# The own tokens' convolution in the own projections, and a new order at the head of the own mixers

**Profiler page.** The page is one execution under the profiler, slowest core; times in us unless marked ns, Lnnn a source line. Parts: engine busy times, 40 slices in busy tenths (PEclk is TensorE's granted clock), DMA queues, the critical chain, the costliest instruction groups (busy, mean ns, idle before and its releaser), DMA issues. The chain is left out here.

```text
span 1409.9 us, 45999 instructions; the slowest of 8 cores (1397.9 to 1409.9 us)
## 1 busy us (share of the span) xinstructions
PE 1200.5 (85%) x20753; PEld 1041.9 (74%) x20753; DVE 615.8 (44%) x1357; ACT 477.4 (34%) x994; POOL 301.7 (21%) x301
## 2 busy tenths in 40 slices
PE   3789899999999999999999997999655683696397
PEld 3679889889999999999999995676535562473165
DVE  3754455345345354354353213310785234461363
ACT  4643433442433333333333203221441103262342
POOL 0143034124133131231241000100632021012200
PEclk9899999899999999999999999999765555595699
DMA  8402111111201202102102144430000016174231
GB/s 225 150 33 62 33 60 35 61 33 33 77 18 62 62 19 77 47 33 77 48 33 65 36 131 104 138 120 2 7 3 6 4 48 165 63 238 124 74 112 60
DMA packets 74721, 97.80 MB, mean 69 GB/s; under 512 B 11079, under 2 KB 62549, under 8 KB 74390
## 3 DMA queue, kind: packets, MB, share of 16 engines
q1 hardware_dynamic: 71008, 89.46, 21.9%
q0 software_dynamic: 2208, 5.03, 1.0%
q10 hardware_dynamic: 1310, 0.37, 0.1%
HBM read 79.91 MB, written 15.49 MB: 68 GB/s over the span
## 5 line engine op out<-in xcount | busy, mean ns | idle before, releaser
L1496 PE MATMUL p_pj<-p_w_high,p_x_high 128*128 128x264 f32 (+3 forms) x704 | 221.6, 315 | 1.4 <-DVE p_w_low L1893 1.4
L1496 PE MATMUL p_pj<-p_x_high,p_w_high 128*128 128x256 f32 x672 | 202.2, 301 | 22.8 <-DVE p_w_low L1893 22.3
L1496 PE MATMUL p_pj<-p_w_low,p_x_high 128*128 128x264 f32 (+3 forms) x704 | 204.6, 291 | 0.1
L1496 PE MATMUL p_pj<-p_w_high,p_x_low 128*128 128x264 f32 (+3 forms) x704 | 204.3, 290 | 0.0
L1496 PE MATMUL p_pj<-p_x_high,p_w_low 128*128 128x256 f32 x672 | 190.4, 283 | 0.0
L1496 PE MATMUL p_pj<-p_x_low,p_w_high 128*128 128x256 f32 x672 | 190.1, 283 | 0.0
L1496 PEld LDWEIGHTS p_pj<-p_x_high,p_w_high 128*128 128x128 f32 x672 | 128.2, 191 | 26.3 <-issue 22.5
L1496 PEld LDWEIGHTS p_pj<-p_w_high,p_x_high 128*128 128x128 f32 (+1 forms) x704 | 133.4, 189 | 10.5 <-DVE p_w_low L1893 0.9
L1496 PEld LDWEIGHTS p_pj<-p_w_low,p_x_high 128*128 128x128 f32 (+1 forms) x704 | 133.8, 190 | 3.3
L1496 PEld LDWEIGHTS p_pj<-p_w_high,p_x_low 128*128 128x128 f32 (+1 forms) x704 | 133.9, 190 | 3.0 <-issue 0.2
L1496 PEld LDWEIGHTS p_pj<-p_x_low,p_w_high 128*128 128x128 f32 x672 | 128.5, 191 | 0.6
(11 more groups left out here) (577 smaller groups left out, 2443.1 us busy)
## 6 DMA issues: line engine op xcount, KB each, us to landing
p_x_raw<-in_x_fm SPq DMA_DIRECT2D x32, 512.0 KB, 7.2
p_x_rows<-in_x_rows SPq DMA_DIRECT2D x16, 1024.0 KB
work<-in_w_in SPq DMA_DIRECT2D x8, 1024.0 KB, 10.7
work<-in_w_in SPq DMA_DIRECT2D x12, 512.0 KB, 6.9
att_rows<-p_rows SPq DMA_DIRECT2D x20, 256.0 KB, 4.0
wo<-in_w_out SPq DMA_DIRECT2D x4, 1024.0 KB
c_kT<-att_rows SPq DMA_DIRECT2D x10, 256.0 KB, 6.7
work<-in_x_fm SPq DMA_DIRECT2D x2, 1024.0 KB, 12.6
```

The costliest lines, as they stand in the source:

```text
L1496: last = mm(out, lhs[a], rhs[b], start=start and n == 0, stop=stop and n == 2)
```

**Starting point.**

| what | before |
|---|---|
| time, median of 3 runs | 1414.57 us (1410.94 to 1483.92) |
| time of the profiled execution | 1411.68 us |
| its span, slowest core (core 3) | 1409.9 us, cores 1397.9 to 1409.9 us |
| mean granted TensorE clock, cores | 0.883 to 0.895 |
| PE busy over the span | 1200.5 us (85%) |
| DVE / ACT / POOL busy | 615.8 / 477.4 / 301.7 us |
| 940 to 992 us (projection): PE / DVE busy, PE clock | 48.35 / 0.00 us, 1.00 |
| 1010 to 1025 us (mixers' head): PE / DVE / ACT / POOL busy, clock | 9.08 / 14.93 / 11.58 / 7.56 us, 0.70 |
| 1025 to 1040 us: the same | 8.59 / 11.74 / 8.24 / 4.42 us, 0.62 |

**Task.**

```python
p = h @ w_in                                    # h = rms(x) * w
# B, gated delta rule: a causal convolution of 4 taps over 768 channels, then SiLU
conv = sum(xcf[:, tap:tap + l] * cw[tap] for tap in range(CONV_W))
conv = jax.nn.silu(conv)
q, k, v = jnp.split(conv, 3, axis=-1)
q = _l2norm(heads(q)) * (B_DK ** -0.5)
k = _l2norm(heads(k))
beta = sigmoid(beta_raw)
g = -exp(a_log) * softplus(a_raw + dt_bias)
o, s_new = _gated_delta_chunked(q, k, v, g, beta, s0)
# C, gated linear recurrence: log of the forget gate, its sums, keys 1 - f, q = silu(q)
# D, causal means over windows 2/4/8/16, a linear map per group, a scale
y = einsum('blgc,gcd->blgd', pooled, pool_w) * pool_scale * silu(gate)
```

**Modification.**

1. `project_own` convolves its channels itself, all 24 operations on VectorE: k and v after the weights of the last group are split, q when the leading columns are there. The results go to `io["work"]` buffers.
2. The last group does its extra rows first; the transposes that make the leading columns and the stored last rows follow behind that unit, in banks of their own.
3. The loads of `own_kv`, `own_z` and `own_i` are issued after the second group's weights, ahead of the third's.
4. The stores wait less at the end: `pool_p` is not waited for in this stage.
5. `own_mixers` has no convolution. ScalarE's tanh of q and k comes right after the gates; SiLU ahead of the sums' operand on VectorE; the key transposes ahead of the pooling weights' matmuls and the turned `kt`; the tanh of the output gates in the middle of the levels.

```diff
+def own_convolved(io):
+    qk = io["work"][3][:, 0:4 * OWN].rearrange("p (n t) -> p n t", n=4)
+    v = io["work"][1][:, 2 * OWN:4 * OWN].rearrange("p (n t) -> p n t", n=2)
+    return [qk[:, n, :] for n in range(4)] + [v[:, n, :] for n in range(2)]
 # project_own
-        units = [u for g in range(len(groups)) for u in [v for v in units if v[0] == g] + [(g, None)]]
+        last = len(groups) - 1
+        units = [u for g in range(len(groups)) for u in
+                 [(g, None)] * (g == last) + [v for v in units if v[0] == g] + [(g, None)] * (g < last)]
+        HALO_AFTER = ends[2]
 # sync
             for n in range(2, 2 * len(groups)):
                 sp.wait_ge(w_low, HALF * (n - 1))
                 fetch_half_group(nc.sync, io, n)
+                if n == 3:
+                    sp.dma_start(own_fm[:, FM_KV:FM_CQ, :], io["own_kv"]).then_inc(early, 16)
+                    sp.dma_start(own_rows[:, :, 0:F_W], by_tile("own_z")).then_inc(early, 16)
+                    sp.dma_start(own_rows[:, :, R_CI:R_CI + BW], by_tile("own_i")).then_inc(early, 16)
 # gpsimd
+                if n == HALO_AFTER + 1:
+                    pool.wait_ge(halo_taken, 3)
+                    pool.dma_start(io["conv_p"], last_rows[:, :]).then_inc(conv_out, 16)
...
-            pool.wait_ge(stored, 32)
+            pool.wait_ge(conv_out, 16)
 # tensor: the 12 transposes that stood behind the loop are now last_channels()
             for n in range(len(units)):
                 project(n)
+                if n == HALO_AFTER:
+                    last_channels()
 # vector
+            for blocks in ((2, 3, 4, 5), (0, 1)):
+                if 0 in blocks:
+                    dve.wait_ge(dve_taken, sum(by_dve(n) for n in range(len(units))))
+                    dve.wait_ge(halo_taken, 1)
+                for tap in range(CONV):
+                    if tap:
+                        dve.wait_ge(convolved, taken)
+                    for n in blocks:
+                        src, wk = own_fm[:, n, tap:tap + OWN], convw[:, n, tap:tap + 1]
+                        ins = (nc.vector.scalar_tensor_tensor(out[n], src, wk, out[n], ALU.mult, ALU.add) if tap else
+                               nc.vector.tensor_scalar(out[n], src, wk, None, ALU.mult))
+                        ins.then_inc(convolved, 1)
+                        taken += 1
 # own_mixers, tensor: after the pooling's first matmuls, G and suffix
             need(pe, "pT_ready", NT)
-            (the pooling weights' matmuls, the turned kt, the sums)
             need(pe, "silu_qk")
-            need(pe, "kcT_ready")
-            need(pe, "yD_ready")
             (keys turned, queries turned)
+            (the sums; then, after squares_ready, the turned kt -> kcT_ps)
             (gram 0, R, gram 1)
+            need(pe, "kcT_ready")
+            (the pooling weights' matmuls -> poolw_ps)
             need(pe, "silu_v")
+            need(pe, "yD_ready")
             (values turned -> turn_ps)
 # scalar
-            need(act, "lk_ready")
-            done(do(kt[:, :, :], kt[:, :, :], ACT.Exp), "kt_ready")
+            done(do(kvc[:, 0:4, :], cv_qk, ACT.Tanh), "tanh_qk")
             (pT copies, G, tanh of cq)
-            (tanh of the three gates, kcT copy, yD copy, tanh of cv)
+            done(do(kvc[:, 4:6, :], cv_v, ACT.Tanh), "tanh_v")
             nc.scalar.preload_act_table_set("natural_log_exp_and_others")
+            need(act, "lk_ready")
+            done(do(kt[:, :, :], kt[:, :, :], ACT.Exp), "kt_ready")
             (squares of keys and queries)
+            (kcT copy ahead of c_decay(0); yD copy after the two decays, ahead of c_decay(1))
...
+                if k == 2:
+                    (tanh of the three gates)
+                    nc.scalar.preload_act_table_set("natural_log_exp_and_others")
 # vector
-            conv(0) ahead of, conv(1..3) behind the gates' steps
+            silu_qk ahead of kx
 # gpsimd
-            out = cv[:, 4:6, :]
-            for tap in range(CONV): two tensor_tensor each
```

More of the change, by code:

```diff
@@ L2213, in project_own @@
         last_rows = sb("last_rows", [CONV - 1, 3 * BW])
-        halo_bank = ctx.enter_context(nc.psum_tensor("a_halo", [P, 512], F32))
+        halo_bank, *last_bank = [ctx.enter_context(nc.psum_tensor(f"a_{n}", [P, 512], F32))
+                                 for n in ("halo", "last0", "last1")]
         pj = [ctx.enter_context(nc.psum_tensor(f"a_pj{n}", [P, 512], F32)) for n in range(RING)]
@@ L2234, in project_own @@
         act_taken, dve_taken = semaphore("act_taken"), semaphore("dve_taken")
+        conv_out, convolved, taps_ready = (semaphore(n) for n in ("conv_out", "convolved", "taps_ready"))
         halo_ps, halo_taken, early = semaphore("halo_ps"), semaphore("halo_taken"), semaphore("early")
@@ L2276, in _ @@
                 .then_inc(loads, 16)
+            by_tile = lambda name: io[name].rearrange("(t p) n -> p t n", p=P)
             for n in range(2, 2 * len(groups)):
@@ L2314, in _ @@
                     n_att += 1
+            wait_taken(pool, len(units) - 1)
             pool.dma_start(io["pool_p"], own_rows[P - PMAX + 1:P, NT - 1, R_DX:R_DX + BW]).then_inc(stored, 16)
-            pool.wait_ge(halo_taken, 3)
-            pool.dma_start(io["conv_p"], last_rows[:, :]).then_inc(stored, 16)
             for sem in att_out:
@@ L2350, in project, with last_channels @@
                 last.then_inc(pj_ps, 1)
+            def last_channels():
+                wait_taken(pe, units.index((1, None)))
+                pe.wait_ge(dve_taken, sum(by_dve(n) for n in range(len(units))))
+                pe.wait_ge(early, 48)
+                pe.wait_ge(loads, 32)
+                for n in range(FM_KV):
+                    cols = slice(OWN_GROUP + n * P, OWN_GROUP + (n + 1) * P)
+                    last = nc.tensor.transpose(halo_bank[:, n * EXTRA:(n + 1) * EXTRA], extra[:, cols], ident[0:EXTRA, 0:EXTRA])
+                last.then_inc(halo_ps, 1)
+                for n in range(3 * BW // P):
+                    last = nc.tensor.transpose(last_bank[n // 4][0:CONV - 1, n % 4 * P:(n % 4 + 1) * P],
+                                               own_fm[:, n, OWN:OWN + FM_LEAD], ident[:, :])
+                last.then_inc(halo_ps, 1)
             for n in range(len(units)):
                 project(n)
[L2356 to L2368, removed]
+                if n == HALO_AFTER:
+                    last_channels()
         @block.scalar
@@ L2422, in _ @@
                     high_weights(2 * g + 5)
[L2423 to L2428, removed]
+                if n == HALO_AFTER:
+                    act.wait_ge(halo_ps, 1)
+                    halo = halo_bank[:, 0:FM_KV * EXTRA].rearrange("p (n t) -> p n t", t=EXTRA)
+                    do(own_fm[:, 0:FM_KV, 0:FM_LEAD], halo[:, :, EXTRA - FM_LEAD:], ACT.Copy).then_inc(halo_taken, 1)
+                    act.wait_ge(halo_ps, 2)
+                    do(last_rows[:, 0:512], last_bank[0][0:CONV - 1, :], ACT.Copy).then_inc(halo_taken, 1)
+                    do(last_rows[:, 512:], last_bank[1][0:CONV - 1, 0:3 * BW - 512], ACT.Copy).then_inc(halo_taken, 1)
         @block.vector
@@ L2476, in _ @@
                     low_weights(2 * g + 5)
+            constants, out, taken = io["own_constants"], own_convolved(io), 0
+            convw = constants.convw
+            dve.wait_ge(constants.loads, 16 * constants.n_loads)
+            nc.vector.tensor_scalar(convw[:, :, :], convw[:, :, :], 0.5, None, ALU.mult).then_inc(taps_ready, 1)
+            dve.wait_ge(taps_ready, 1)
+            dve.wait_ge(early, 48)
+            for blocks in ((2, 3, 4, 5), (0, 1)):
[11 more added lines that the diff above has]
+                        taken += 1
         program.close()
@@ L2515, in sb @@
             return ctx.enter_context(nc.sbuf_tensor(f"o_{name}", shape, F32))
+        io["own_constants"] = self
         self.io, self.loads = io, io["own_loads"]
@@ L2579, in own_mixers @@
         acc, tmp = sb("acc", [P, 2, PAIRS * CHUNK]), sb("tmp", [P, 2, PAIRS * CHUNK])
-        cv, kvc = sb("cv", [P, 6, OWN]), sb("kvc", [P, 6, OWN])
-        squares = cv[:, 0:4, :]
+        squares, kvc = sb("squares", [P, 4, OWN]), sb("kvc", [P, 6, OWN])
+        cv_qk = io["work"][3][:, 0:4 * OWN].rearrange("p (n t) -> p n t", n=4)
+        cv_v = io["work"][1][:, 2 * OWN:4 * OWN].rearrange("p (n t) -> p n t", n=2)
         gates, lns = sb("gates", [P, 2, OWN_UNITS]), sb("lns", [P, 2, OWN_UNITS])
@@ L2593, in own_mixers @@
         vb, r = sb("vb", [P, NT, 2, 2, D]), sb("r", [P, NT, 2, 2, D])
-        cv_tap = vb[:, :, :, :, :].rearrange("p t o a d -> p (t o a d)").rearrange("p (n t) -> p n t", n=2)
         kbgT = sb("kbgT", [P, PAIRS, P])
@@ L2627, in own_mixers @@
             pT_ready poolw_ps yD_ready G_ps G_ready suffix_ps kx_ready kg_ready kcT_ps kcT_ready gate_tanh
-            gates_done gates_weighted qc_tanh qc_ready conv_qk conv_v tanh_qk tanh_v silu_qk silu_v squares_ready keys_ps queries_ps lengths_ready
```

(44 more changed lines are left out.)

**Effect.** Faster: a run takes 1.0% less time than it did.

The changed kernel took 1398.86 us (median, 1397.66 at the lowest) against 1415.95 us for the kernel before (one run more than in the table above). The ratio to the kernel before is 0.9899, with a 95% interval from 0.9868 to 0.993: 14 us less (10 to 19), a clear gain of 1.0%. The ratio is taken over the fast runs alone, as one run of each kernel (1483.92 and 1431.47 us) fell in a slower state of the chip. The profiled execution took 1397.66 us.

The account below looks back on a forecast made before the run. The prediction took TensorE to bound the projection and a VectorE, ScalarE and TensorE chain the head of the own mixers. Its terms, -15 + 5.5 - 2.5, gave 12 us less: 1401 us, with 1393 to 1411 holding 8 times in 10.

Parts of the forecast that it names:

- The convolution goes into idle time of VectorE: Projection stage: the 24 taps go where VectorE idles for 56.16 us, about 0.68 us each, 16 us in all, hidden.
- The squares come 15 us earlier: Head of the own mixers: ScalarE takes the tanh straight after the gates, so the keys' squares start about 15 us earlier.
- The 32 matmuls of the pooling weights and their copy, in their new place ahead of the turned values, give back 5 to 6 us: Own mixers: 4.99 us of matmuls and a copy of about 1 us delay the values VectorE needs for the inverse.
- The projection's end gives 2.5 us, as the sample rows and their halo move one unit forward and the last stores' wait is lost: End of the projection: about 2.5 us less, from losing the last stores' wait as 24 sample rows and halo move forward.
- The early loads cost nothing: Projection: loads ahead of the third group's weights count nothing, as those weights are needed some 30 us after their fetch.
- The strongest way to the other side: Loads hold third-group weights up to 12 us; TensorE's low clock in the mixers' head eats most gain: about 1420 us.
- Later stages shift: Stages behind the changed part: they should simply shift, with no gain or loss of their own counted.
- the give-back: Own mixers: the new order's loss from pooling-weight matmuls and their copy ahead of the turned values, 5.5 us in the sum.

**Why the gain came, and where the prediction was off.**

The kernel took 1398.86 us instead of 1415.95 us; the forecast was 12 us less, 1401 us.

The main cause: before the change, two chains of nearly the same length held back the squares of the delta rule's keys, and the change cuts both. One was VectorE's convolution, whose last tap ended 29.9 us after the start of the mixers (12 taps from 1012.44 us to 1024.39 us on core 3, where the mixers start at 994.48 us). The other was ScalarE's program order, in which the tanh of q and k stood behind the copy of the pooling's result. The timeline of ScalarE before the change, core 3:

```profile
1023.28 1.01 ACT L2953 ACTIVATE own_rows<-o_T 128x1024 f32<-128x1024 f32 x1
1024.43 1.91 ACT L2955 ACTIVATE o_kvc<-o_cv 128x2048 f32<-128x2048 f32 x1
```

The copy ends at 1024.29 us, the last tap at 1024.39 us, and the tanh starts at 1024.43 us. On five of the eight cores the tanh starts within 0.1 us of the last tap's end; on the other three it starts 1.7 to 1.9 us behind it, so that there ScalarE's order was the longer chain.

Cutting the first alone (convolution moved, mixers in their old order, beside the projection's changes) made the squares 3.1 us earlier and left the total within its noise; cutting the second alone (mixers in the new order, convolution still in them) made them 1.0 us later, as ScalarE waited 21.00 us with everything behind it for the taps, and the kernel took 1.0016 of the time. With both cut the squares came 16.2 us earlier and the recurrence 13.3 us, and the kernel took 0.9899 of the time.

The steps of the prediction:

- *The convolution goes into idle time of VectorE.* Right: 15.2 us of taps against 16 forecast, and 21.41 us of idle time still behind them. With the convolution left out of the projections the mixers start 99.75 us after the first query unit, with it 99.74 us.
- *The squares come 15 us earlier.* 16.2 us measured, and the new order runs as forecast, with the tanh of q and k right after the gates (997.10 us, behind one table load). But the forecast named the convolution alone as what held the squares back. With the convolution moved and nothing else in the mixers changed they came only 3.1 us earlier; the forecast's price holds for the two changes together, which it did not take apart.
- *The 32 matmuls of the pooling weights and their copy, in their new place ahead of the turned values, give back 5 to 6 us.* At the point it named, the first product with the turned values, 6.0 us were given back (14.05 us from the logs instead of 8.07). But it was taken for the price at the end, and that was mis-sized: between the logs and the first level of the inverse only 2.3 us remain (27.0 against 24.8 us). With these matmuls and their copy left out of the changed kernel, the first product came 6.5 us earlier, the first level 4.8 us and the recurrence 3.4 us. So the place costs 3.4 us at the recurrence. The forecast did not see that GpSimd's masks wait for these matmuls too, and now run while VectorE waits. Before, VectorE's two products beside them took 3.38 us; now they take 1.28 us. The timelines of VectorE before (core 3) and after (core 4), and of GpSimd after:

```profile
1046.59 3.38 DVE L3102 TENSOR_TENSOR o_Ml<-o_Ml,work 128x512 f32<-128x512 f32 x2
```

```profile
1035.73 1.28 DVE L3129 TENSOR_TENSOR o_Ml<-o_Ml,work 128x512 f32<-128x512 f32 x2
```

```profile
1028.58 6.21 POOL L3294 TENSOR_TENSOR o_Am<-work,o_masks 128x512 f32<-128x512 f32 x5 [2.77 <-PE o_T L2845]
```

GpSimd's five masks end at 1034.79 us, VectorE's products begin at 1035.73 us. This returns 1.9 us in the median of the cores. Another 1.3 us return in the first step of the inverse on TensorE, from VectorE's transpose ahead of it to ScalarE's copy behind it (5.03 us before, 3.69 us after, medians); why, no run shows.

- *The projection's end gives 2.5 us, as the sample rows and their halo move one unit forward and the last stores' wait is lost.* 2.0 us measured, and 2.0 us too with this part of the change alone. The rows move to the head of the last group, four units forward. On core 3 before and core 4 after, the stretch from the last projection matmul to the start of the mixers shrinks by 3.0 us (7.2 to 4.2), and the projections in front of it take 1.0 us more, with the transposes now between two units (8 of them, as the trace has it, not 12). How much of the 3.0 us is the store's wait, and how much the transposes, no run separates.
- *The early loads cost nothing.* Right: the third group's weights are split 12.40 us behind the first query unit, before 12.41 us.
- *The strongest way to the other side: these loads hold the weights up by as much as 12 us, and TensorE stays at the low clock level through the busier head of the mixers.* The first half did not happen. The second did in part: the recurrence starts 101.98 us after the start of the mixers on the core where the higher level came first, and 106.67 and 108.41 us on the two where it came last (before, the cores lay from 117.40 to 120.71 us). That is up to 3.1 us behind the median of 105.33 us, not most of the gain.
- *Later stages shift.* Right: 295.1 us from the recurrence to the end before, 295.7 us after.

Summed at the recurrence: -16.2 to the squares, +2.9 given back behind them and -2.0 from the projection's end, so -15.3 us, where the forecast had -15 + 5.5 - 2.5 = -12 us and the measured times say -14 us (10 to 19 less). The mis-sized term is the give-back, 2.6 of the 3.3 us by which the sums differ. The forecast of 1401 us does not say from which time its 12 us go off: from the median of 1414.57 us they give 1402.6 us, from the profiled 1411.68 us 1399.7 us.

One view shows why VectorE's taps in the old place cost more than their own time. Before, the first four taps took 7.06 us beside GpSimd's share of the convolution; in the projections the four that answer them take 1.68 us. The step behind them, on the logs of the gates, took 2.94 us beside GpSimd and takes 1.26 us after the change. The timelines of VectorE and of GpSimd before the change, core 3:

```profile
1004.24 2.94 DVE L3049 SCALAR_TENSOR_TENSOR o_ls<-own_rows,o_lab 128x1056 f32<-128x1056 f32 x1
```

```profile
1004.11 1.96 POOL L3250 TENSOR_TENSOR o_vb<-own_fm,o_convw 128x1024 f32<-128x1024 f32 x1
1006.15 3.25 POOL L3253 TENSOR_TENSOR o_cv<-o_cv,o_vb 128x1024 f32<-128x1024 f32 x1
```

The Trainium skill, page "SBUF — State Buffer", section "SBUF: two separate sides", says that VectorE and GpSimd share one pair of ports to SBUF, and that whichever first starts an instruction that needs the pair holds it for the whole of that instruction. The trace agrees in direction: with GpSimd idle the same 1056-column step takes 1.26 us, beside GpSimd's operations of 1.96 and 3.25 us it took 2.94 us. That it is this pair, and not another cause, no run here separates.

**What to carry to other kernels.**

When two chains end at the same place, the trace need not name both: the tanh at 1024.43 us stands right behind its engine's own copy, with no wait before it, though the last tap that it needs had ended only 0.04 us before. Cutting one such chain then looks nearly worthless: here the one gained 3.2 us at the recurrence, the other cost 3.0 us, and the two together gained 13.4 us. So build each half alone and both together before a half is dropped. Work that was moved out of a stage paid in full here only when the engine that uses its result did not stand behind something else in its own program order. A step moved off one path onto another should be priced at the next join behind it, not where it lands: here the pooling weights' matmuls cost 6.5 us at the landing, 4.8 us at the first level of the inverse and 3.4 us at the recurrence.

**What the hardware showed that was not expected.**

After the change the head of the mixers runs at TensorE's pace, and that pace differs from core to core. In every core the pooling's matmuls start at the low level (1.2 GHz of 2.4), 7.1 us after the last matmul of the projections. When the higher level came differed: on core 6 it was 4.4 us after the first pooling matmul, on core 4 behind all of them. The timeline of TensorE after the change on core 6:

```profile
988.49 0.67 PE L2779 MATMUL o_T<-o_pool_step,own_rows 128*64 128x128 f32 x2
...
989.11 0.41 PE L2779 MATMUL o_T<-o_pool_step,own_rows 128*64 128x128 f32 x2
...
993.07 2.05 PE L2791 MATMUL o_K<-o_masks,o_ls 128*128 128x128 f32 x16
```

The two matmuls of a row take 0.67 us and, from 989.11 us, 0.41 us. The granted clock in windows of 4 us (columns: window, its length, PE busy and count, clock, DMA share, GB/s), core 6 and then core 4:

```profile
992.00:996.00 4.00, 4.00 (x29) 1.00 0.00 0
996.00:1000.00 4.00, 3.44 (x26) 1.00 0.00 0
```

```profile
996.00:1000.00 4.00, 4.00 (x26) 0.50 0.00 0
1000.00:1004.00 4.00, 4.00 (x20) 0.50 0.00 0
1004.00:1008.00 4.00, 4.00 (x22) 0.66 0.00 0
```

From the first pooling matmul to the first sums over the gates' logs (`o_K<-o_masks,o_ls`) core 6 needs 8.41 us and cores 4 and 5 need 11.41 us, for the same instructions; the squares follow, at 18.60 and at 22.86 and 23.32 us after the start. Before the change this stretch did not decide the squares: six of the eight cores needed 9.85 to 10.18 us, as the sums waited for VectorE's logs, and the two that needed 11.4 us had their squares at 36.2 us like the median. The clock level reached them elsewhere: on the three cores with squares at 37.9 to 38.1 us the 32 matmuls of the pooling weights, which ScalarE's chain waits for, took 6.91 to 7.09 us, on the five with squares at 36.2 us 3.78 to 5.13 us. The Trainium skill, page "TensorE: Matmul & The Clock Gate", section "What's actually happening", describes the two levels, 1.2 GHz after idle time and 2.4 GHz after sustained work; the rows agree with the two levels, with clocks of 0.50 and 1.00, but on core 4 the higher one came only after 14 us of matmuls without a pause.

In the run that released the matmuls 2.9 us earlier, seven of the eight cores began at the low level as well, after an idle time of 4.15 us; the eighth began at the high one and fell to the low one 0.7 us later, in the middle of its matmuls. So the gap ahead of the mixers may cost twice, once as idle time and once as the slower level behind it; no run here removes the gap, so this is not shown.
